# Router stage of a two-layer trunk: one transposition of the residual tiles instead of two, with two copies out of each bank

**Profile.** The page is one execution under the profiler, slowest core; times in us unless marked ns, Lnnn a source line. Parts: engine busy times, 40 slices in busy tenths (PEclk is TensorE's granted clock), DMA queues, the critical chain, the costliest instruction groups (busy, mean ns, idle before and its releaser), DMA issues.

```text
span 3128.2 us, 49550 instructions
## 1 busy us (share of the span) xinstructions
PE 3031.3 (97%) x21890; PEld 1613.6 (52%) x21890; DVE 1238.6 (40%) x2400; ACT 606.8 (19%) x1349; POOL 231.3 (7%) x372
## 2 busy tenths in 40 slices
PE   7999999999998999999999999999999989999998
PEld 4555665656556444444455546665565464444443
DVE  4459543364353121221254794532644331112113
ACT  3241001143423100000032300011534230000001
POOL 0011000111001000000100200001010010000000
PEclk9999999999999999999999999999999989999999
DMA  6245342422333999999941542333224249999997
GB/s 268 92 139 198 131 148 100 157 92 73 131 128 130 360 402 396 403 397 392 385 188 54 207 175 96 143 142 129 75 73 158 98 166 385 396 403 398 390 399 296
DMA packets 102261, 695.54 MB, mean 222 GB/s; under 512 B 11754, under 2 KB 25110, under 8 KB 66720
## 3 DMA queue, kind: packets, MB, share of 16 engines
q1 hardware_dynamic: 75296, 613.97, 50.2%
q0 software_dynamic: 20704, 62.80, 6.8%
q10 hardware_dynamic: 6048, 15.62, 1.3%
HBM read 618.66 MB, written 73.68 MB: 221 GB/s over the span
## 4 chain that ended last, share of the span: by engine, by line
PE 84%; DMA 12%; ACT 2%; DVE 1%; issue 0%; SPq 0%; POOL 0%; ACTq 0%; DVEq 0%; POOLq 0%
PE unit L973 14%; PE unit L927 12%; PE unit L1445 8%; PE work L1448 8%; PE work L1445 7%; PE unit L985 4%; DMA ring<-in_w_e_gate 4%; DMA arena<-in_w_e_gate 4%; PE unit L964 4%; PE unit L1004 4%; PE unit L1316 4%; PE unit L917 3%; DMA ring<-in_w_e_down 2%; PE work L941 1%; PE unit L1269 1%; PE work L1137 1%
## 5 line engine op out<-in xcount | busy, mean ns | idle before, releaser
L973 PE MATMUL unit<-hT,ring 128*128 128x512 f32 x1024 | 452.6, 594 | 0.0
L1445 PE MATMUL unit<-ring,arena 128*32 128x512 f32 x3136 | 351.5, 592 | 1.4 <-ACT hT L1879 1.4
L973 PEld LDWEIGHTS unit<-hT,ring 128*128 128x128 f32 x1024 | 189.4, 190 | 217.7 <-issue 217.7
L1448 PE MATMUL work<-ring,arena 128*32 128x256 f32 x4608 | 272.7, 380 | 6.0 <-DMA ring<-in_w_e_gate 5.8
L2447 DVE SCALAR_TENSOR_TENSOR arena<-work,arena 32x256 f32<-32x256 f32 x128 | 61.7, 482 | 546.3 <-PE work L1448 544.8
L927 PE MATMUL unit<-hT,ring 128*128 128x512 f32 x512 | 222.2, 592 | 0.0
L1448 PEld LDWEIGHTS work<-ring,arena 128*32 128x32 f32 x4608 | 146.8, 110 | 145.5 <-issue 58.7
L1445 PEld LDWEIGHTS unit<-ring,arena 128*32 128x32 f32 x3136 | 101.6, 110 | 221.0 <-issue 208.3
L1918 ACT ACTIVATE arena<-work 128x512 f32<-128x512 f32 x32 | 19.1, 598 | 823.8 <-PE work L1462 823.8
L1545 ACT ACTIVATE xT<-unit 128x512 f32<-128x512 f32 x92 | 54.9, 596 | 598.9 <-PE unit L973 393.0
L1445 PE MATMUL work<-ring,arena 128*32 128x512 f32 x1472 | 166.4, 592 | 2.8 <-ACT arena L1919 2.1
(11 more groups left out here) (420 smaller groups left out, 3908.6 us busy)
## 6 DMA issues: line engine op xcount, KB each, us to landing
ring<-in_w_e_gate SPq DMA_DIRECT2D x50, 2048.0 KB, 14.8
ring<-in_w_e_up SPq DMA_DIRECT2D x48, 2048.0 KB, 14.4
ring<-in_w_e_down SPq DMA_DIRECT2D x46, 2048.0 KB, 16.3
ring<-in_w_in SPq DMA_DIRECT2D x32, 2048.0 KB, 12.8
ring<-in_w_ada SPq DMA_DIRECT2D x24, 2048.0 KB, 9.5
arena<-in_w_e_down SPq DMA_DIRECT2D x18, 2048.0 KB, 15.0
arena<-in_w_e_up SPq DMA_DIRECT2D x16, 2048.0 KB, 14.2
arena<-in_w_e_gate SPq DMA_DIRECT2D x14, 2048.0 KB, 17.3
```

Of the source, the lines that this page charges most:

```text
L973: last = mm(bank[:, :], w[:, k, m * P:(m + 1) * P], hT[:, k, 0:TS], start=k == 0, stop=k == KD - 1)
L1445: last = mm(big[SLOTP * c:SLOTP * c + SLOTP, :], x[:, s0:s0 + SLOTP], w[:, kk, 512 * (c // 2):512 * (c // 2) + 512], start=k == 0, stop=k ...
L1448: last = mm(low[SLOTP * c:SLOTP * c + SLOTP, 0:256], xp, w[:, kk, 256 * c:256 * c + 256], start=k == 0, stop=k == KD - 1)
```

**Old kernel.**

| what | value |
|---|---|
| time, median of 3 runs | 3135.7 us (3134.07 to 3138.81) |
| span of the profiled execution | 3128.2 us |
| TensorE matmuls busy | 3031.3 us (97%) |
| VectorE busy | 1238.6 us (40%) |
| ScalarE busy | 606.8 us (19%) |
| GpSimd busy | 231.3 us (7%) |
| chain that ended last | PE 84%, DMA 12%, ACT 2%, DVE 1% |
| DMA traffic | 695.54 MB, mean 222 GB/s |

**Task.**

```python
x = x + gt1 * (merged @ lw['w_out'])
h2 = rmsnorm(x, lw['g_norm2']) * (1.0 + sc2) + sh2
x = x + gt2 * expert_choice_ffn(h2, lw['w_router'], lw['w_e_gate'], lw['w_e_up'], lw['w_e_down'])

def expert_choice_ffn(h, w_router, w_gate, w_up, w_down):
    ...
    aff = jax.nn.softmax((xt @ w_router).astype(jnp.float32), axis=-1)
    gate, idx = lax.top_k(aff.T, cap)
    xe = jnp.take(xt, idx, axis=0)
    hid = jax.nn.silu(jnp.einsum('ecd,edf->ecf', xe, w_gate)) * jnp.einsum('ecd,edf->ecf', xe, w_up)
    ye = jnp.einsum('ecf,efd->ecd', hid, w_down) * gate[..., None].astype(h.dtype)
    y = jnp.zeros_like(xt).at[idx.reshape(-1)].add(ye.reshape(-1, D))
    return y.reshape(B, T, D)
```

**Change tried.** The second round of transpositions is gone. Each bank of the first round is copied out twice by ScalarE: scaled into `h2tok`, then unscaled into `xrow`. A bank is turned anew only when both copies of it are done. The five stores to `moesum` stay where the second round's stores were in ScalarE's order, behind the copies of the gates.

```diff
                 def turn_x(first, last_, banks, src):
                     for n in range(first, last_):
-                        t, half = n % (2 * NT) // 2, n % 2
-                        if n:
-                            pe.wait_ge(sig["x_kept"], 4 * NT * l + n - 1)
+                        t, half = n // 2, n % 2
+                        if n >= 2:
+                            pe.wait_ge(sig["x_kept"], 4 * NT * l + 2 * n - 2)
                         for k in range(4):
                             last = tr(banks[half][:, tile_t(k)], src[:, 4 * half + k, tile_t(t)], ident)
                         last.then_inc(sig["x_turned"], 1)
...
-                pe.wait_ge(sig["x_kept"], 4 * NT * l + 2 * NT)
+                pe.wait_ge(sig["x_kept"], 4 * NT * (l + 1))
...
                 pe.wait_ge(sig["gates_ready"], l + 1)
-                turn_x(2 * NT, 4 * NT - 4, (W[4], ps[1]), xT)
                 pe.wait_ge(sig["slots_ready"], 3 * l + 2)
...
                 turn_rows(0)
-                turn_x(4 * NT - 4, 4 * NT, (W[4], ps[1]), xT)
-                pe.wait_ge(sig["x_kept"], 4 * NT * (l + 1))
                 for e in range(NE + 1):
...
                 def keep_h(first, last_):
                     for n in range(first, last_):
                         t, half = n // 2, n % 2
-                        act.wait_ge(sig["x_turned"], 4 * NT * l + n + 1)
+                        act.wait_ge(sig["x_turned"], 2 * NT * l + n + 1)
                         a_(h2tok[:, t, 512 * half:512 * half + 512], W[4 + half][:, :], ACT.Copy, scale=rstd[:, t:t + 1])\
                             .then_inc(sig["x_kept"], 1)
+                        a_(xrow[:, t, 512 * half:512 * half + 512], W[4 + half][:, :], ACT.Copy).then_inc(sig["x_kept"], 1)
                         if half:
-                            act.wait_ge(sig["x_kept"], 4 * NT * l + n + 1)
+                            act.wait_ge(sig["x_kept"], 4 * NT * l + 2 * n + 1)
                             act.dma_start(h2rows[l][tile_t(t), :], h2tok[:, t, :]).then_inc(sig["rows_moved"], 16)
 
-                def keep_x(first, last_):
-                    for n in range(first, last_):
-                        t, half = n // 2 - NT, n % 2
-                        act.wait_ge(sig["x_turned"], 4 * NT * l + n + 1)
-                        a_(xrow[:, t, 512 * half:512 * half + 512], (W[4], ps[1])[half][:, :], ACT.Copy)\
-                            .then_inc(sig["x_kept"], 1)
+                def store_x():
                     act.wait_ge(sig["x_kept"], 4 * NT * (l + 1))
                     for t in range(NT):
                         act.dma_start(moesum[l][tile_t(t), :], xrow[:, t, :]).then_inc(sig["sum_begun"], 16)
...
-                keep_x(2 * NT, 4 * NT)
+                store_x()
```

**Forecast.** The prediction took the router chain into expert 0, then the expert weight stream, as bounds. Per layer 2.9 + 2.6 + 1.0 - 1.4 - 1.6 = +3.5 us, twice +7.0 us, gave 3142.7 us, range 3133.5 to 3151.

**Effect.** New time over old: 1.0021, so close to no change.

The changed kernel takes 3142.9 us (median of 20 runs, 3138.05 to 3154.3), the kernel before, run beside it, 3138.96 us (20 runs, 3133.64 to 3145.11). The ratio is 1.0021 with a 95% interval of 1.0012 to 1.0029: 6.6 us slower, 3.8 to 9.1 us by the interval. The two medians alone differ by 3.9 us, at the lower edge of it. TensorE's matmuls are busy 4.0 us less (3027.3 us), ScalarE 3.0 us less (603.8 us), and the mean granted clock of TensorE fell from 0.991 to 0.986.

What follows compares the result with a forecast made beforehand.

Steps and rivals of the forecast that it cites:

- The removed wait: Ahead of expert 0's products: they wait for VectorE (1019.6 us), no longer for the last unscaled copies (1021.0 us), saving 1.4 us.
- The two bounds named: Whole kernel: a chain through the router into expert 0, then the expert weight stream, DMA 99% busy at 388 GB/s.
- Copies that delay the gather's issue: First round on ScalarE: twice the copies delay the root about 1.9 us, the last four another 1.0 us; +2.9 us.
- The store beside expert 0's gather: Store beginning about 1009 us shares DMA engines with the weight load and expert 0's gather (6.36 us); +2.6 us.
- The store's leaving the weight stream: Beginning of the weight stream: of the store's 6.7 us, an estimated 1.6 us lay there and is saved.
- Experts that start at the lower clock: Between gather and experts: without transpositions keeping TensorE busy, the experts start at the lower clock level; +1.0 us.
- The strongest rival: Store slips past the gather without cost, clock up in time: -0.1 us a layer, 3135.5 us; no separate chance given.

**Why the forecast of 3142.7 us held, with terms that missed both ways.**

The kernel became slower, 3142.9 us and a ratio of 1.0021 (1.0012 to 1.0029) to the kernel before. **The largest cause is ScalarE's ten second copies, which lie on the chain that leads through the router to expert 0's gather: the gather is issued 2.5 us later in a layer. With the second copies left out (so that the residual is missing from the result) and the five stores to the experts' sum put back into the gap between gather and first reload, the kernel took 0.9999 of the time before (0.9990 to 1.0008); with the stores in that gap and the copies kept, 1.0019 (1.0010 to 1.0028).** The other large term is TensorE's clock at the first expert products, +2.0 us in a layer: with the stores in that gap, both copies kept and uncopied transpositions put back on TensorE, the kernel took 1.0003 (0.9993 to 1.0012). So the loss went away with either term, once the stores were back in the gap. The removed wait gave back 1.5 us.

- **The two bounds named, the chain into expert 0 and behind it the weight stream: the first right, the second only in part.** The first reload of a chunk was issued 9.3 us later in layer 0 (1035.8 us against 1026.5 us), and every reload of the next seven experts kept just this distance. What is lost ahead of the first product is not made up behind it: from there on 510.4 us and 552.2 us pass, 510.3 us and 551.8 us before. But what keeps the distance there is TensorE and not the stream. In the kernel before, behind the first products of layer 0 (PE is the first pair of numbers behind the length, DMA share the last number but one):

```profile
1024.66:1090.66 66.00, 66.00 (x809) 27.37 (x804) 9.83 (x22) 5.64 (x11) 2.40 (x2) 1.00 1.00 383
1090.66:1190.66 100.00, 100.00 (x1226) 41.62 (x1222) 19.87 (x42) 5.23 (x12) 7.05 (x6) 1.00 1.01 401
```

Both are full, and TensorE has no idle time. In the 509.8 us to the next adaLN load it waits 4.1 us for chunks. The forecast took 99% of DMA time in the row from 1018 us to 1250 us for the bound, and passed over the 231.23 of 232.00 us for which TensorE is busy in the same row.

- **The removed wait, said to save 1.4 us: right.** From the turning of expert 0's rows to the first products 4.0 us pass in place of 5.5 us, since only VectorE's scaling is left in between.

- **Copies that delay the gather's issue by 2.9 us: right in its sum (2.5 us), put together otherwise.** In layers without a drop of TensorE's clock in the output projection the reciprocal root of the context tokens' norms came 1.45 us later (1.9 us forecast) and the gather's issue only 1.2 us, because the products that spread the gates were faster (2.28 us in place of 2.81 us for the first sixteen). The rest is clock drops. In 7 of 14 layers with two copies the 64 products of the output projection behind the first four half tiles took 8.3 to 8.6 us in place of 7.16 us, and the gather was then issued 3.1 us later still; in none of 8 layers with one copy did they. Were the drop blind to the copies, no drop in those 8 would come about twice in a hundred times. This is weaker than it looks: three of the seven drops follow a stage whose first products already ran slow (6.3 us in place of 3.67 us), and without such layers it is 4 of 11 against none of 7, eleven in a hundred; and four of the 8 layers are of the kernel before, whose two traced spans lie 5 us under its median. Just ahead of these products TensorE waits 1.42 us and 0.41 us for second copies; before, it waited 0.94 us and 0.16 us. That this idle time lets the clock fall is argued, not shown: no run changed it alone.

- **The store beside expert 0's gather, said to cost 2.6 us: the mechanism right, the term three times too large in what it changed.** The gather took 8.1 us on the mean of four layers, 7.4 us before, +0.8 us. The forecast started from layer 0's 6.36 us, the shortest of the four of before; the other three took 7.6 to 7.8 us. That the store lengthens the gather is shown by moving it: with the store issued behind the gather's landing the gather took 6.5 us on the mean of ten layers, 1.6 us less. That this is below the 7.4 us of before goes with the load of the fourth chunk, though no run moved that load alone. Over the 14 layers with no store ahead, the gather took 6.3 us on the mean where this load was issued more than 3.1 us ahead of it (nine layers) and 7.5 us where less than 3 us (five layers, three of them of the kernel before). In the changed kernel the load led by 3.2 to 4.5 us; against 6.3 us at such a lead the store cost about 1.8 us, by estimate, and the longer lead hid 1 us of it. The Trainium skill, page "DMA: Bandwidth & Descriptors", section "Queues, rings and completion order", says that each DMA engine takes turns between the queues that have work, a packet at a time. The traces agree as far as the gather is longer with a third transfer under way; that the turns go packet by packet no run here shows. With the copies left out and the store early, the gather was issued 3.3 us sooner on the mean of two layers, took 10.3 us in place of 8.1 us and landed 1.1 us sooner. So an earlier issue alone brought no gain clear of noise (1.0021), and neither did a clear road for the gather alone (1.0019).

- **The store's leaving the weight stream, said to bring 1.6 us: this step failed.** Nothing of it came; behind the first products the changed kernel takes 0.3 us more, not 1.6 us less. The forecast took every microsecond of DMA work in the stream for time, but in the kernel before TensorE waits for no chunk in the first 166 us there, so the end of the store that reached into the stream had held nothing up. Issued behind expert 0's gate, where all 6.7 us of the store's DMA time (2.6 MB at 388 GB/s) lie in the stream, it cost 2.5 to 5 us; an estimate from these is that some 2 to 4 us of such work find room.

- **Experts that start at the lower clock, said to cost 1.0 us: the mechanism right, the term half its size.** The first 32 products took 5.0 to 6.5 us in four layers, 3.64 us before, +2.0 us. In layer 0 of the profiled execution the granted clock was 0.50 from 1018 us to 1030 us, which is 1.2 GHz, with TensorE idle until the gather landed, and stood at 1.00 from 1034 us. The Trainium skill, page "TensorE: Matmul & The Clock Gate", section "What's actually happening", says that the lower clock is the default state and activity releases it; the traces agree, as uncopied transpositions of nine half tiles in the places of the former ten brought these products to 3.64 to 4.5 us, and with the store in its gap the time from 1.0019 to 1.0003. The second round of transpositions had been useful by keeping the clock up, besides what it computed.

- **The strongest rival, 3135.5 us by a store that slips past the gather and a clock that is up in time:** it did not come for the changed kernel, but both of its conditions, made by hand (store in the gap, filling), gave a time of 3135.72 us, beside 3135.3 us for the kernel before. The match is in the time alone: the rival's sum counted on 1.6 us from the stream, which did not come.

The total was met because errors cancelled, and by luck in the base: the forecast added 7.0 us to 3135.7 us, while the kernel before ran at 3138.96 us beside the changed one, and 3142.9 us is 3.9 us above that by the medians and 6.6 us by the ratio. The errors were, in us a layer: the costs of the gather and of the copies were put 1.8 and 0.4 too high, the cost of the clock 1.0 too low, and the stream's gain, 1.6, was none. Worked out from four layers' traces the change costs 8.2 us, and the timing says 6.6 us; the traces of the kernel before are of executions 5 us under its median, so the traces can overstate it.

Left open: with the store behind expert 0's gate and TensorE filled with uncopied transpositions the kernel measured 1.0020 where its one trace says 1.0035, and the transpositions alone, with the store early, showed no gain in time (1.0022) although its first products were 1.4 us a layer shorter. Differences of 3 us are at the edge of what these runs resolve.

**What to carry to other kernels.**

Work that an engine does while it would wait anyway can be worth keeping: here ten redundant half-tile transpositions a layer kept TensorE's clock up and put a 2.6 MB store into a gap of idle DMA time, and taking them out moved their copies from a place beside the gather to the one chain that everything behind waits for. When two readings of a buffer are merged, look for where the second one lands: ask what waits for each of its copies, and place only the reading that the chain needs there. And when several things stand in series before one landing, remove them together before judging any: taking out the copies alone gained nothing that could be measured (1.0021), nor did moving the store alone (1.0019), and both together removed the whole loss (0.9999).

**What the runs showed of the hardware that was not expected.**

- An indirect gather's landing followed its issue only in part: issued 3.3 us sooner into the same traffic it landed 1.1 us sooner (9.26 us and 11.42 us of transfer in place of 8.1 us); with the store out of the way it took 4.7 to 7.7 us.
- TensorE's clock can drop in a dense stretch: 64 products at 7.16 us or at 8.3 to 8.6 us, in half of the layers with the longer waits ahead of them (whether these cause it is not shown). These drops may also be why the spread of the changed kernel's runs (3138 to 3154 us) is wider than that of the kernel before (3134 to 3145 us).
- A store of 2.6 MB has three prices by its place: 1.6 us beside the gather, 0 to 1.4 us in the gap before the first reload (three kernels, behind the first products), 2.5 to 5 us behind it in the weight stream.
